# ScalarE order in a forgetting-attention layer: the exponential of two steps on, ahead of the step's PSUM copies

## The chip, the cores and the metric

The kernel runs on one core of one Trainium2 chip. The metric is the device time of one execution in microseconds (us); lower is better. The core has five instruction streams that meet only at semaphores: TensorE (PE; its weight loads are listed apart as PEld), VectorE (DVE), ScalarE (ACT), GpSimd (POOL) and SyncE (SP, which issues DMAs). Each of them takes its instructions in the order in which the program lists them.

## What is computed

The reference is one inference step of a two-layer decoder trunk (width 1024, 16 heads of 64, 4 key heads) for a prompt of 1024 new tokens and 8 sample tokens with a paged past of 2048 tokens. Layer 0 mixes tokens with stick-breaking attention, layer 1 with forgetting attention, and after each mixer stands a convolutional feed-forward block. Only layer 1's mixer is touched here. Cut to what matters:

```python
def forgetting_attention(q, k, v, log_f, q_off):
    cum = lax.cumsum(log_f.astype(jnp.float32), axis=1)
    ...
        z = jnp.einsum('bqngd,bsnd->bngqs', qg, k) * scale
        decay = cum[..., pos][..., None] - cum[..., None, :]
        visible = key_pos[None, :] <= pos[:, None]
        p = jax.nn.softmax(jnp.where(visible, z + decay, -jnp.inf), axis=-1)
        o = jnp.einsum('bngqs,bsnd->bqngd', p.astype(v.dtype), v)
```

## The kernel before

The program runs layer 0's projections and mixer, its feed-forward block, layer 1's projections and mixer, its feed-forward block. `attention(l, first)` is called for both mixers; `fox` is true for layer 1, the softmax layer.

In `attention` the prompt's work is cut into 128 steps `N`: 16 heads of 8 blocks of 128 queries. The blocks of a head are taken in the order 0, 7, 1, 6, 2, 5, 3, 4, so that even steps are narrow (1 to 4 blocks of keys, 128 to 512 columns) and odd steps wide (8, 7, 6, 5 blocks, 1024 down to 640 columns). Two neighbouring steps always have 9 blocks together and form a pair `p`. Below, steps 0 to 7 of a head are meant where a number under 8 stands.

The way of one step through the engines in the softmax layer:

- PE `scores(N)` (L1569, L1572): scores into PSUM, issued three iterations early.
- DVE `read_scores(N)` (L1770, then L1773): adds the decay, writes `rows[N % 4]`, takes the row maximum and negates it (`s_neg`); issued two iterations early.
- ACT `mid(N)` (L1955): the exponential of `rows` in place, with the row sum from an accumulator read; issued two iterations early.
- DVE `invert(N)` (L1778): the reciprocal of the sum; issued one iteration early.
- POOL (L2059): multiplies the row by that reciprocal.
- PE `turn(N)` (L1586): turns the row's 128-wide blocks into one of three PSUM banks (`TB = 3`), four blocks to a bank, called a group.
- ACT and DVE `copy_turned(N)` (L1971 and L1787): copies a group from its bank to `wt`. Groups of turned weights go to ACT and DVE in turn: in each run of four steps, to ACT that of step 0, the second of step 1 and the first of step 3; to DVE the first of step 1, that of step 2 and the second of step 3.
- PE `values(p)` (L1601): value products of the pair, two iterations behind; ACT `store_right` (L1977) and DVE `store_o` (L1793) bring them to SBUF.

The three banks are shared with the sample tokens' work, which is spread over the same iterations. Up to step 60 PE also turns cached keys (`turn_keys`, L1612, copied by ACT at L1984), scores them (`score_keys`, L1629, copied by ACT at L1990) and turns those scores (`turn_scores`, L1638, copied by DVE at L1805). This is called the key stage below. Then follow a softmax over all sample scores, most of it on DVE (the middle stage), and from step 77 on the products with cached values (`sum_values`, L1676, gathered at L1687; the value stage). A group that takes a bank waits until the group three before it has been copied (`bank_free`).

The order on each engine is written out by hand in one loop over `N`. ACT's, before the change, is: `store_right` of an older pair on odd steps; the copy of cached scores; `copy_turned(N)`; `mid(N + 2)`; `copy_keys`; once per head a DMA of the decay row. DVE's is: `invert(N + 1)`, `read_scores(N + 2)`, the copy of turned cached scores, `copy_turned(N)`, the low part of new queries once per head (L1748), `store_o` on odd steps, and the sample tokens' softmax in a few iterations.

Of the kernel before, what the change touches and what calls it, by code (L numbers as in the profile page):

```python
# [30 lines left out]
def trunk_program(nc, x_prompt, x_sample, cache_k, cache_v, cache_logf, state_conv, page_table,  # L31
# [26 lines left out]
    with ctx:  # L58
# [1305 lines left out]
        STEPS = NH * ST  # L1364
# [18 lines left out]
        def attention(l, first):  # L1383


            fox = l == 1
# [79 lines left out]
            def units_at(table, N):  # L1466
                return [u for u, step in enumerate(table) if step == N]
# [26 lines left out]
            def keys_of(N):  # L1494
                return (block_of(N) + 1) * P

            def buffer_of(N):
                return z_ps[block_of(N) // 4]

            def blocks_of(N, g):  # L1500
                j0 = groups[g][0]
                return j0, min(j0 + 4, block_of(N) + 1)

            def wt_columns(N, j0, j1):

                first = block_of(N - 1) + 1 if N % 2 else 0
                return slice((first + j0) * P, (first + j1) * P)
# [8 lines left out]
            def queries_at(N):  # L1516

                h = (N + 3) // ST + 1
                return [h] if (N + 3) % ST == 1 and 2 <= h < NH else []
# [6 lines left out]
            with phase() as block:  # L1526
# [416 lines left out]
                def _(act):  # L1943
                    def load_decay(h):
                        if h >= 2:
                            act.wait_ge(s_read, ST * (h - 1))
                        act.dma_start(ncum[h % 2][:, :], ncum_dram[h:h + 1, :].partition_broadcast(P)).then_inc(s_nc[h % 2], 16)

                    def mid(N):
                        L = keys_of(N)  # L1950
                        z = buffer_of(N)[:, 0:L]
                        if fox:
                            st = stat[:, N % 4, :]
                            act.wait_ge(s_neg, N + 1)
                            nc.scalar.activation(rows[N % ROWS][:, 0:L], rows[N % ROWS][:, 0:L], ACT.Exp, bias=st[:, 1:2],  # L1955
                                                 accum_out=st[:, 2:3]).then_inc(s_mid, 1)
                            return
                        if N >= ROWS:
                            act.wait_ge(s_t, of_step[N - ROWS][-1] + 1)
                        act.wait_ge(s_z, N + 1)  # L1960
                        nc.scalar.activation(rows[N % ROWS][:, 0:L], z, ACT.Sigmoid).then_inc(s_sig, 1)
                        nc.scalar.activation(z, z, ACT.Sigmoid, scale=-1.0).then_inc(s_mid, 1)  # L1962

                    def copy_turned(N):
                        for g in of_step[N]:
                            if groups[g][1] == "act":
                                j0, j1 = blocks_of(N, g)
                                if N >= 4:
                                    act.wait_ge(s_pv, N // 2 - 1)
                                act.wait_ge(s_t, g + 1)  # L1970
                                nc.scalar.activation(wt[N // 2 % 2][:, wt_columns(N, j0, j1)], t_ps[g % TB][:, 0:(j1 - j0) * P], ACT.Copy)\  # L1971
                                    .then_inc(s_ta, 1)

                    def store_right(p):
                        out, right = output(p, 1)
                        act.wait_ge(s_pv, p + 1)
                        nc.scalar.activation(out, right, ACT.Copy).then_inc(s_right, 1)  # L1977

                    def copy_keys(u):
                        g = of_unit[u]  # L1980
                        if u >= 4:
                            act.wait_ge(s_ks, (u - 4) // 2 + 1)
                        act.wait_ge(s_t, g + 1)
                        nc.scalar.activation(kt[u % 4][:, :], t_ps[g % TB][:, :], ACT.Copy).then_inc(s_ta, 1)  # L1984

                    def copy_score_rows(quad):
                        act.wait_ge(s_ks, quad + 1)
                        if quad >= 1:
                            act.wait_ge(s_t, of_quad[quad - 1] + 1)
                        nc.scalar.activation(score_rows[:, :], dec[:, 0:2 * P], ACT.Copy).then_inc(s_rows, 1)  # L1990

                    def soft_plus():
                        wait_copied(act, of_quad[QUADS - 1])
                        act.wait_ge(s_q, 2 * HG - first.HEADS)
                        nc.scalar.preload_act_table_set(EXP_LN_SET)
                        nc.scalar.activation(part[:, :, :, :], score[:, :, :, :], ACT.Abs).then_inc(s_ca, 1)
                        act.wait_ge(s_ca, 1)
                        nc.scalar.activation(part[:, :, :, :], part[:, :, :, :], ACT.Exp, scale=-1.0).then_inc(s_ca, 1)
                        act.wait_ge(s_ca, 2)
                        nc.scalar.activation(part[:, :, :, :], part[:, :, :, :], ACT.Ln, bias=1.0).then_inc(s_ca, 1)  # L2000
                        nc.scalar.preload_act_table_set(SIGMOID_SET)

                    def weigh():
                        act.wait_ge(s_cd, SUMS + (9 if fox else 4))
                        if not fox:
                            nc.scalar.preload_act_table_set(EXP_LN_SET)
                        nc.scalar.activation(score[:, :, :, :], score[:, :, :, :], ACT.Exp).then_inc(s_ca, 1)
                        if not fox:
                            nc.scalar.preload_act_table_set(SIGMOID_SET)
# [6 lines left out]
                    ahead = 2 if fox else 3  # L2016
                    for N in range(STEPS):
                        if N >= 3 and N % 2 == 1:
                            store_right((N - 3) // 2)
                        for quad in units_at(k_scored, N - 1):  # L2020
                            copy_score_rows(quad)
                        copy_turned(N)
                        if N + ahead < STEPS:
                            mid(N + ahead)
                        for u in units_at(k_step, N):
                            copy_keys(u)
                        for h in queries_at(N):
                            if fox:
                                load_decay(h)
                        if not fox and N == SCORED + 1:  # L2030
                            soft_plus()
                        if N == V_FIRST - 1:
                            weigh()
                        if N in (STEPS - 3, STEPS - 2):
                            for p in range(2):
                                out.act_piece(act, 2 * (N - STEPS + 3) + p)
# [92 lines left out]
```

## Time and profile before

| | us |
|---|---|
| median of 3 runs (range) | 2842.54 (2842.41 to 2847.08) |
| profiled execution, its own time | 2844.47 |
| its span, first to last instruction | 2842.7 |
| PE busy / PEld busy in the span | 2702.0 (95%) / 2522.2 (89%) |
| DVE / ACT / POOL busy | 1387.8 (49%) / 932.5 (33%) / 1001.0 (35%) |
| softmax layer's mixer, about | 1586 to 1978 |

The profiled execution lies within the range of the runs. The mean granted TensorE clock is 0.981 of full speed. Shares over the whole span mix two feed-forward stages, in which PE is all but always busy, with two attention stages in which the engines hand work to one another; the change lies in the second attention stage alone, so its rows are taken from there.

### The profile page before, as it was taken

How to read it: one execution, taken by the hardware profiler on the slowest of the kernel's cores; microseconds unless marked ns; L12 is line 12 of the kernel's file. 1: busy time of each engine (PE TensorE's matmuls, PEld its weight loads, DVE VectorE, ACT ScalarE, POOL GpSimd, SP SyncE). 2: the span in 40 equal slices, each digit the busy share in tenths (PEclk: the TensorE clock that was granted, in tenths of full speed). 3: DMA queues.
4: the chain of work that ended last, by engine and by line, in shares of the span. 5: the costliest groups of instructions: out<-in, count | busy, mean ns of one | idle time of the engine just before them, and what ended most of it. 6: DMA issues, size and time to landing. Idle time of an engine off the chain costs nothing. (4 is left out here: it accounts for less than half of the span.)

```text
span 2842.7 us, 49256 instructions
## 1 busy us (share of the span) xinstructions
PE 2702.0 (95%) x18940; PEld 2522.2 (89%) x18940; DVE 1387.8 (49%) x2041; ACT 932.5 (33%) x1425; POOL 1001.0 (35%) x583
## 2 busy tenths in 40 slices
PE   8989978899999999999999899788999999999998
PEld 7977646699999999999999777566999999999998
DVE  3157778754434333333552566866343333333345
ACT  4148766632111211112231466355221211111112
POOL 2136657622222222222221466475222232222221
PEclk9999989999999999999999999899999999999999
DMA  4123304410111111111111343243111111111111
GB/s 154 49 64 98 90 21 116 118 60 31 45 54 49 44 44 44 48 55 45 46 37 52 105 128 104 64 139 111 48 44 57 44 44 44 55 48 44 44 45 68
DMA packets 176335, 185.28 MB, mean 65 GB/s; under 512 B 30326, under 2 KB 165967, under 8 KB 175860
## 3 DMA queue, kind: packets, MB, share of 16 engines
q1 hardware_dynamic: 173580, 172.66, 19.5%
q10 hardware_dynamic: 2448, 9.44, 1.0%
q8 instruction: 97, 1.59, 0.2%
q0 software_dynamic: 144, 1.05, 0.1%
q14 instruction: 66, 0.54, 0.1%
HBM read 173.24 MB, written 10.04 MB: 64 GB/s over the span
## 5 line engine op out<-in xcount | busy, mean ns | idle before, releaser
L484 PE MATMUL psum<-x_hi,w_hi 128*128 128x344 f32 x2688 | 577.1, 323 | 9.0 <-POOL w_lo L535 7.6
L484 PE MATMUL psum<-x_lo,w_hi 128*128 128x344 f32 x2688 | 571.0, 321 | 0.0
L484 PE MATMUL psum<-x_hi,w_lo 128*128 128x344 f32 x2688 | 568.7, 320 | 0.0
L484 PEld LDWEIGHTS psum<-x_hi,w_hi 128*128 128x128 f32 x2688 | 450.7, 189 | 11.3 <-issue 9.7
L484 PEld LDWEIGHTS psum<-x_lo,w_hi 128*128 128x128 f32 x2688 | 455.3, 189 | 0.0
L484 PEld LDWEIGHTS psum<-x_hi,w_lo 128*128 128x128 f32 x2688 | 449.0, 188 | 0.0
L1128 POOL TENSOR_TENSOR act_lo<-gate,act_hi 128x1032 fp32r<-128x1032 f32 x44 | 106.3, 2415 | 705.0 <-ACT act_hi L1086 705.0
L938 POOL TENSOR_TENSOR w_lo<-raw,w_hi 128x2048 fp32r<-128x2048 f32 x44 | 203.4, 4623 | 418.3 <-ACT w_hi L934 418.3
L1141 DVE TENSOR_TENSOR xT<-psum,xT 128x1032 f32<-128x1032 f32 x168 | 206.9, 1232 | 261.4 <-PE psum L484 257.2
L2059 POOL TENSOR_SCALAR rows<-rows,stat 128x128 f32<-128x128 f32 (+7 forms) x128 | 219.4, 1724 | 146.6 <-DVE stat L1778 145.8
L1149 DVE TENSOR_TENSOR a_pad<-psum,rstd 128x1032 f32<-128x1032 f32 x44 | 54.2, 1233 | 384.5 <-PE psum L484 384.5
L1586 PEld LDWEIGHTS psum<-ident,rows 128*128 128x128 f32 x1152 | 129.9, 144 | 117.6 <-issue 52.7
L1586 PE MATMUL psum<-ident,rows 128*128 128x128 f32 x1152 | 187.2, 288 | 42.2 <-POOL rows L2059 31.2
L934 ACT ACTIVATE w_hi<-raw 128x2048 fp32r<-128x2048 f32 x44 | 84.3, 1916 | 414.4 <-DMA raw<-in_ffn_w_b_dram 207.7
L1084 ACT ACTIVATE conv<-conv 128x1032 f32<-128x1032 f32 x44 | 46.9, 1067 | 521.5 <-DVE conv L1172 521.5
L1761 DVE TENSOR_TENSOR_SCAN keep<-psum,skip 128x128 f32<-128x128 f32 (+7 forms) x128 | 173.2, 1354 | 81.9 <-ACT psum L1962 80.0
L484 PE MATMUL psum<-act_hi,down_hi 128*128 128x344 f32 x996 | 211.2, 320 | 0.9 <-DVE xT L1141 0.9
L484 PE MATMUL psum<-act_hi,down_lo 128*128 128x344 f32 x996 | 211.6, 321 | 0.0
L484 PE MATMUL psum<-act_lo,down_hi 128*128 128x344 f32 x996 | 209.6, 319 | 0.0
L2069 POOL TENSOR_TENSOR rows<-rows,keep 128x128 f32<-128x128 f32 (+7 forms) x128 | 154.3, 1206 | 118.2 <-DVE keep L1761 113.9
L1569 PE MATMUL psum<-k_hi,queries 128*128 128x512 f32 (+3 forms) x384 | 157.0, 409 | 27.4 <-DVE keep L1761 22.0
L1601 PE MATMUL psum<-wt,tokv 128*64 128x128 f32 x2304 | 172.7, 285 | 6.6 <-DVE oT L1793 6.0
(252 smaller groups left out, 4179.6 us busy)
## 6 DMA issues: line engine op xcount, KB each, us to landing
kpage<-in_cache_k_dram SPq DMA_DIRECT2D x256, 128.0 KB, 2.0
vpage<-in_cache_v_dram SPq DMA_DIRECT2D x256, 128.0 KB, 2.0
raw<-in_ffn_w_a_dram SPq DMA_DIRECT2D x22, 1024.0 KB, 5.0
raw<-in_ffn_w_b_dram SPq DMA_DIRECT2D x22, 1024.0 KB, 5.0
raw<-in_ffn_w_down_dram SPq DMA_DIRECT2D x22, 1024.0 KB, 4.8
raw<-in_w_qkv_dram SPq DMA_DIRECT2D x10, 1024.0 KB, 5.0
ncum<-ncum_scratch ACTq DMA_DIRECT2D x16, 512.0 KB, 3.9
raw<-in_w_o_dram SPq DMA_DIRECT2D x6, 1024.0 KB, 5.1
```

Source lines behind the costliest of these rows:

```text
L484: last = nc.tensor.matmul(out[:, c, 0:NG], w[:, k, cols], r(k)[:, c * NG:(c + 1) * NG], start=(k == 0 and part == 0), stop=(k == kt - 1 an ...
L934: nc.scalar.activation(dst, src, ACT.Copy).then_inc(self.s_hi, 1)
L938: nc.gpsimd.tensor_tensor(dst, src, hi.bitcast(F32), ALU.subtract).then_inc(self.s_lo, 1)
L1128: nc.gpsimd.tensor_tensor(act_lo[:, m, :], gate[m][:, :], act_hi[:, m, :].bitcast(F32), ALU.subtract).then_inc(s_alo, 1)
L1141: nc.vector.tensor_tensor(thirds(xT[:, t, :]), acc[side][:, :, 0:NG], thirds(xT[:, t, :]), ALU.add).then_inc(s_added, 1)
L1149: nc.vector.tensor_tensor(thirds(a_pad[m][:, 2:2 + TOK]), acc[0][:, :, 0:NG], thirds(rstd[:, :]), ALU.mult).then_inc(s_acopy, 1)
L1569: last = nc.tensor.matmul(out[:, c0:c1], q, keys[:, h // HG % 2, c0:c1], start=(keys is k_hi), stop=(keys is k_lo))
L1586: last = nc.tensor.transpose(t_ps[g % TB][:, (j - j0) * P:(j - j0 + 1) * P], rows[N % ROWS][:, j * P:(j + 1) * P], ident[:, :])
L1601: last = nc.tensor.matmul(o_ps[p % 2][m % 2][:, e * P:(e + 1) * P], tokv[:, j, kv], wt[p % 2][:, wt_columns(2 * p + e, j, j + 1)], start=( ...
L1761: nc.vector.tensor_tensor_scan(backwards(keep[N % PB], SEQ - L, SEQ), backwards(buffer_of(N), 0, L), skip[:, 0:L], 1.0, ALU.mult, ALU.max) ...
L2059: nc.gpsimd.tensor_scalar(rows[N % ROWS][:, 0:L], rows[N % ROWS][:, 0:L], stat[:, N % 4, 3:4], None, ALU.mult).then_inc(s_w, 1)
L2069: nc.gpsimd.tensor_tensor(rows[N % ROWS][:, 0:L], rows[N % ROWS][:, 0:L], keep[N % PB][:, SEQ - L + 1:SEQ + 1], ALU.mult).then_inc(s_w, 1)
```

## The change

In the softmax layer (`fox`) ACT's iteration `N` issues `mid(N + 2)`, the exponential of two steps on, ahead of `copy_turned(N)` instead of behind it. In the other layer the order stays. No instruction is added or taken away, and no other engine's order is touched.

```diff
                         for quad in units_at(k_scored, N - 1):
                             copy_score_rows(quad)
+                        if fox and N + ahead < STEPS:
+                            mid(N + ahead)
                         copy_turned(N)
-                        if N + ahead < STEPS:
+                        if not fox and N + ahead < STEPS:
                             mid(N + ahead)
                         for u in units_at(k_step, N):
                             copy_keys(u)
```

## Rows read from the trace of the kernel before

**Rows 1.** Busy time by stretch: start:end, length, PE, PEld, DVE, ACT, POOL, PEclk, DMA, GB/s.

```profile
1978.30:2842.70 864.40, 856.22 (x5428) 852.28 (x5428) 356.48 (x343) 179.37 (x155) 218.94 (x58) 1.00 0.15 50
...
1640.00:1775.00 135.00, 131.41 (x1255) 103.49 (x1251) 92.22 (x309) 94.33 (x224) 88.74 (x55) 1.00 0.42 111
1775.00:1840.00 65.00, 49.18 (x335) 36.90 (x332) 52.89 (x121) 24.51 (x55) 32.58 (x22) 0.87 0.20 63
1840.00:1972.00 132.00, 113.15 (x1117) 87.21 (x1116) 87.84 (x266) 67.02 (x161) 88.47 (x54) 0.97 0.45 134
```

**Rows 2.** Who waited for whom, 1586 to 1970: us in total, times, longest.

```profile
POOL rows L2059 <- DVE stat L1778: 145.8, 68, 5.8
...
DVE stat L1778 <- ACT rows L1955: 54.3, 76, 2.1
```

**Rows 3.** Timeline, value stage: start, us, instruction, idle before and its releaser.

```profile
1886.52 0.86 PEld L1586 LDWEIGHTS psum<-ident,rows 128*128 128x128 f32 x8 [1.08 <-POOL rows L2059]
...
1887.04 0.15 DVE L1773 TENSOR_SCALAR stat<-stat 128x1 f32<-128x1 f32 x1
...
1887.71 0.60 ACT L1971 ACTIVATE wt<-psum 128x512 f32<-128x512 f32 x1 [2.03 <-PE psum L1586]
...
1888.01 0.42 DVE L1793 TENSOR_TENSOR oT<-psum,oT 64x256 f32<-64x256 f32 x1
1888.20 1.03 ACT L1955 ACTIVATE rows<-rows,stat 128x896 f32<-128x896 f32 x1
...
1889.36 0.16 DVE L1778 RECIPROCAL stat<-stat 128x1 f32<-128x1 f32 x1 [0.94 <-ACT rows L1955]
...
1889.62 3.75 POOL L2059 TENSOR_SCALAR rows<-rows,stat 128x896 f32<-128x896 f32 x2 [2.25 <-DVE stat L1778]
...
1892.19 0.75 PEld L1586 LDWEIGHTS psum<-ident,rows 128*128 128x128 f32 x7 [1.86 <-POOL rows L2059]
```

**Rows 4.** DVE's timeline: the reciprocals of the same head's later wide steps.

```profile
1894.49 0.16 DVE L1778 RECIPROCAL stat<-stat 128x1 f32<-128x1 f32 x1 [0.26 <-ACT rows L1955]
...
1899.20 0.16 DVE L1778 RECIPROCAL stat<-stat 128x1 f32<-128x1 f32 x1 [0.42 <-ACT rows L1955]
...
1904.39 0.16 DVE L1778 RECIPROCAL stat<-stat 128x1 f32<-128x1 f32 x1 [1.03 <-ACT rows L1955]
```

**Rows 5.** Groups by line, 1840 to 1972: busy, mean ns, idle before, releasers.

```profile
L1778 DVE RECIPROCAL stat<-stat 128x1 f32<-128x1 f32 x47 | 7.7, 163 | 22.8 <-ACT rows L1955 22.3
```

**Rows 6.** PEld's waits for POOL, windows 1640:1760, 1780:1840, 1840:1972, in this order.

```profile
PEld psum L1586 <- POOL rows L2059: 4.3, 7, 0.9
...
PEld psum L1586 <- POOL rows L2059: 13.9, 11, 4.1
...
PEld psum L1586 <- POOL rows L2059: 24.5, 24, 2.3
```

**Rows 7.** Timeline, middle stage.

```profile
1812.68 2.40 DVE L1850 TENSOR_TENSOR score<-score,small 128x2176 f32<-128x2176 f32 x1
...
1818.27 0.86 PEld L1586 LDWEIGHTS psum<-ident,rows 128*128 128x128 f32 x8 [4.05 <-POOL rows L2059]
```

**Rows 8.** Timeline, key stage, step 55.

```profile
1707.52 0.39 ACT L1990 ACTIVATE score_rows<-psum 128x256 f32<-128x256 f32 x1
...
1707.80 0.59 ACT L1971 ACTIVATE wt<-psum 128x512 f32<-128x512 f32 x1
...
1708.28 1.15 ACT L1955 ACTIVATE rows<-rows,stat 128x1024 f32<-128x1024 f32 x1
1708.44 0.20 PEld L1638 LDWEIGHTS psum<-ident,score_rows 128*128 128x128 f32 x2 [0.27 <-ACT wt L1971]
```

**Rows 9.** PEld's timeline, value stage, a slow link.

```profile
1930.17 0.86 PEld L1586 LDWEIGHTS psum<-ident,rows 128*128 128x128 f32 x8 [2.27 <-POOL rows L2059]
...
1934.82 0.34 PEld L1569 LDWEIGHTS psum<-k_hi,queries 128*128 128x128 f32 x1
...
1938.88 0.22 PEld L1586 LDWEIGHTS psum<-ident,rows 128*128 128x128 f32 x2 [0.33 <-issue]
```

## Prediction

> **What bounds the kernel now.** I read the busy time by stretch first. Behind the softmax layer's mixer stands a feed-forward stage with PE busy 856.22 of 864.40 us [rows 1]; it begins when the mixer is done and nothing in it waits for the mixer's pace, so what the mixer gains or loses moves the end by as much. Inside the mixer the three stages differ. In the key stage PE is busy 131.41 of 135 us. In the middle stage DVE has the most work, 52.89 of 65 us. In the value stage no engine is full: PE 113.15 of 132, the others 67 to 88 [rows 1]. So the value stage is where a chain of waits should be looked for.
>
> The waits name it: POOL waited 145.8 us for DVE's reciprocal, and DVE 54.3 us, 76 times, for the exponential [rows 2]. How the ring closes is seen in one link of the timeline, from the turn of step 1 to that of step 3 [rows 3]. PE turns step 1 from 1886.52. ACT can copy step 1's second group at 1887.71, and only behind it, at 1888.20, comes the exponential of step 3 (896 columns), though its maximum had been negated at 1887.04 + 0.15 = 1887.19. DVE's reciprocal follows at 1889.36 after 0.94 us of idling for the exponential, POOL's multiply at 1889.62, and PE turns step 3 at 1892.19, after waiting 1.86 us. So a copy that waits for a turn holds the exponential of the turn after next, and the ring is two steps long: 1892.19 - 1886.52 = 5.67 us.
>
> **The change part by part.** Nothing is added or removed. Moved are 126 exponentials, each with its accumulator read, past one or no copy on ACT's queue; no DMA is moved past another.
>
> *Value stage.* In that link the exponential could run from 1887.19. It took 1888.20 to 1889.33 (0.03 before the reciprocal), 1.13 us with its accumulator read, so it would end at 1888.32. DVE, in its own order, has the pair's addition at 1888.01 for 0.42 us ahead of the reciprocal, so the reciprocal comes at about 1888.45 and not 1889.36: 0.91 us earlier, nearly all of the 0.94 that DVE idled [rows 3]. POOL's multiply and the turn follow by the same. I therefore take DVE's idle time ahead of a wide step's reciprocal for what the link can give: 0.94, 0.26, 0.42 and 1.03 on the head's four links [rows 3, 4], together 2.65 us. The window has 47 reciprocals, 5.9 heads [rows 5], so 15.6 us by this count. From above it is bounded by what PE waits for POOL there: 24.5 us in 24 waits [rows 6]. Some of each is PE's own: a turn can start some 0.3 us late where it waits for nobody, as with the 0.33 put down to issue in [rows 9]. At 0.3 each that leaves 24.5 - 7.2 = 17.3 us. From below the gain may be little: the reciprocal still stands behind DVE's own copy of the same turn and the addition, and on the 0.26 link that queue is almost as late as the exponential. I take two thirds of 17.3, that is 11.6 us, because in heads with more value sums PE's own order will end last before the whole wait is gone. Bounds: 4.5 (below, in the second rival) and 17.3.
>
> *Middle stage.* PE waits 13.9 us for POOL [rows 6], but the longest, 4.05 us, follows DVE's subtraction over all sample scores, 2.40 us at 1812.68, which stands ahead of the reciprocal [rows 7]. Here DVE's own work sets the pace. I take 2 us; bounds 0 and 5, about half of what is left of 13.9 without that wait.
>
> *A slow link.* At 1930.17 a turn had waited 2.27 us; the next weight loads of the scores take 0.34 us at 1934.82, and step 3 turns at 1938.88, 8.71 us after step 1 instead of 5.67 [rows 9]. The granted clock over 1840 to 1972 is 0.97, so PE was partly on the lower of its two levels (1.2 and 2.4 GHz), and it came there after a stretch with little work. With shorter waits I expect this to go away: 3 us. Bounds: 0, and 6 if the like happens to the middle stage, whose clock is 0.87 [rows 1].
>
> *Key stage.* Here the change can cost. PE waits only 4.3 us for POOL in 120 us [rows 6], a gain of at most that and a little more over the whole stage: I take 4.3. Against it: the turned cached scores take the bank that a group of step `N` itself held if the step has two groups of weights, one of keys and one of scores. By the tables in the code that is so, with the first group given to ACT, at seven steps: 15, 19, 23, 35, 39, 55, 59. At step 55 ACT copies cached scores from 1707.52, then the group, 1707.80 to 1708.39, and PE turns scores at 1708.44, 0.27 us late [rows 8]. With the exponential (1.15, and its accumulator read: 1.3 us) ahead of the group, the group is done 1.3 us later, and PE with it. That is four times (15, 23, 39, 55) 1.3; in the other three the wide turn is longer and the exponential shorter, and I take 0.7. Sum 5.2 + 2.1 = 7.3 us. Nothing hides it, since PE is full. The stage then loses 3.0 us. Bounds: a gain of 6 if the exponential starts early enough, and a loss of 28 (first rival).
>
> Of this stage the Trainium skill says otherwise. Its page "Perfetto Trace Analysis", section "Identifying the Most-Contended Engine", holds matmul busy time to be a poor measure of how near PE is to its limit and wants the share of weight loads instead. By the row that share is 103.49 of 135, or 77%, and by the rule there is room in a stage that I call full; the third rival says what that would give. By my reading the stage loses 3 us, by the rule it could gain.
>
> *What waits behind.* The exponential now waits for DVE's maximum at the head of ACT's queue, with the step's copies, the key copy and once a head the decay row's DMA behind it. The key copy and the DMA stood behind it before. The copies are wanted by the value products, a whole turn later, and by the bank three groups on; outside the key stage a step brings one or two groups, and these three banks reach back two steps.
>
> *Sum.* 11.6 + 2 + 3 - 3.0 = 13.6 us less. The profiled execution took 2844.47 (span 2842.7 and 1.8 around it), so 2830.9; it lies 1.9 above the median of the runs. For the median: 2842.5 - 13.6 = **2829 us**, 0.5% faster. A change within 0.2%, 5.7 us, can hardly be told from none.
>
> **Rivals.** *First, slower: the banks.* In the key stage the late copies hold not seven turns but every turn of cached scores, 32 of them, by 1 us, the mean of the above: 32 us lost, less 4.3 gained there. With 16.6 gained elsewhere that is 11 us slower, 2854. It decides against the change once the 32 lose more than (16.6 + 4.3) / 32 = 0.65 us each. For it: three banks, some three groups a step there, ACT busy 94 of 135 us [rows 1]. Against it: by the tables the other 25 take the bank of an older step or of a DVE copy. Chance 0.13.
>
> *Second, no difference: DVE takes ACT's place.* The reciprocal is also behind DVE's copy of the same turn and the addition. If all four links give as little as the smallest, some 0.2 us each, the value stage yields 0.8 x 5.9 = 4.7 us, the key stage takes 3.0 of them, and the slow link stays: 2841. For it: the 0.26 link. Against it: the worked link, in which DVE is ready 0.91 us early. Chance 0.17.
>
> *Third, more.* The key stage gives, too, since PE's waits there are partly latency and not work. If the rate of 0.94 us per wide link held for 28 wide steps of its seven heads but for the seven bad ones, 21 x 0.9 = 19 us, less 7.3: 12 gained in place of 3 lost, so 2814. For it: 23% of the stage without a weight load. Against it: only 4.3 us of PE's waits name POOL. This is the rule above as a mechanism here. Chance 0.12.
>
> **How the numbers follow.** My forecast has the remaining 0.58; its own range, by the value stage's 5 to 17 and the other bounds, is 2819 to 2838. The range with at most 2 in 10 left out takes in the second rival and the third but not the first: 2814 to 2843. Faster by over 0.2%: forecast and third rival, and a little of the second, 0.73. Within: most of the second and a little of the forecast, 0.14. Slower: 0.13.
>
> **What would show it.** In the value stage DVE's idle time for the exponential should fall from 22.3 to under 8 us, the wait of the turns for POOL from 24.5 to about 13, and the wide link from 5.67 to about 4.7. In the key stage the wait of the scores' turn (L1638) for ACT's copy should grow to some 7 us. I am wrong if DVE's waits go and PE's don't (second rival), or if the key stage gets longer by more than 15 us (first).

## The result and the profile after

The changed kernel is slower: 2851.83 us, median of 10 runs (2847.79 to 2857.82), against 2844.14 us for the kernel before in the same comparison. The ratio is 1.0029, 95% interval 1.002 to 1.0039: a difference of 0.3%, small but clear of noise. The forecast was 2829 us with a range of 2814 to 2843, so it had the wrong sign and the time is outside the range.

Busy time by stretch of the changed kernel, in the columns of [rows 1]. First comes the feed-forward stage, then the key, middle and value stages:

```profile
1988.60:2853.00 864.40, 856.13 (x5428) 852.19 (x5426) 356.53 (x343) 178.88 (x155) 218.96 (x58) 1.00 0.15 50
1640.00:1785.00 145.00, 134.82 (x1270) 105.04 (x1272) 93.67 (x315) 95.41 (x229) 89.69 (x55) 1.00 0.40 106
1785.00:1850.00 65.00, 49.29 (x337) 36.72 (x332) 52.66 (x120) 25.17 (x55) 32.65 (x22) 0.84 0.19 62
1850.00:1982.00 132.00, 114.06 (x1123) 88.01 (x1122) 86.77 (x267) 69.26 (x161) 88.76 (x54) 0.97 0.45 134
```

The feed-forward stage is what it was. The key stage, with about the same work, takes 145 us and not 135 [rows 1]. For the middle and value stages, windows of the same length as before hold about the same work (in the value stage 1123 matmuls, 1117 before), so the gain forecast for them isn't there.

DVE's reciprocals, one per step, give a finer ruler. The table sets the start of a step's reciprocal against that of the same step in the kernel before, from step 0 on (a minus sign is ahead of the kernel before). It is worked out from the start times in the traces; the other columns are the experiments below.

```
step  after key_only late_only key_noholds key_holds key_swap before_12 after_12 late_12 late_static
  8   +0.4   +0.6     +0.2       +0.3       +0.9      +0.1      -0.2     +0.3     -0.2     +0.1
 24   +3.3   +3.4     +0.2       +1.1       +2.6      +1.9      -0.2     +3.2     -0.2     +0.1
 40   +5.9   +6.0     +0.2       +1.3       +5.2      +2.3      -0.2     +5.8     -0.2     +0.1
 64   +9.5   +9.6     +0.2       +2.4       +7.2      +4.7      -0.2     +9.4     -0.2     +0.1
 76  +10.0  +11.3     -0.5       +3.0       +6.5      +6.5      -0.1     +9.1     -2.0     -0.6
 98   +5.7  +11.7     -6.4       +4.2       +6.4      +6.5      +0.2     +3.2     -6.2     -4.9
104   +8.6  +11.7     -4.4       +4.2       +6.4      +6.5      +0.2     +2.1     -7.4     -6.1
127   +9.3  +12.1     -2.7       +2.0       +7.3      +6.7      -2.6     -1.0    -10.8    -10.1
```

In the changed kernel 9.5 us are lost by step 64. Kernels with the same order as before in the key stage (late_only, before_12, late_12, late_static) lie within 0.2 us of it at step 64, so the differences of the others are clear. The value stage, from step 76, wins back 4.3 us by step 98 and loses 3.6 by the end.

*Key stage.* What PE waited for from 1595 to 1785 in the changed kernel (us in total, times, longest):

```profile
PEld psum L1638 <- ACT wt L1971: 7.6, 8, 1.4
PE psum L1638 <- ACT wt L1971: 5.5, 7, 1.2
...
PEld psum L1586 <- POOL rows L2061: 3.3, 8, 0.4
PE psum L1586 <- ACT wt L1971: 3.2, 7, 0.7
...
PE psum L1612 <- ACT wt L1971: 1.7, 2, 1.2
```

The same in the kernel before, 1595 to 1775:

```profile
PEld psum L1638 <- ACT wt L1971: 0.8, 3, 0.3
...
PEld psum L1612 <- ACT wt L1971: 0.2, 1, 0.2
```

All that the matmuls themselves (PE) waited for there, in the kernel before:

```profile
PE psum L1586 <- POOL rows L2059: 2.4, 6, 0.5
PE psum L1586 <- ACT kt L1984: 0.6, 2, 0.4
PE psum L1586 <- DVE wt L1787: 0.2, 1, 0.2
```

Matmuls now wait for ACT's copy of turned weights: the turned cached scores 5.5 us, the turn of weights 3.2, the turned keys 1.7. That is 10.4 us, and none of these three PE waits is in the kernel before. In exchange PE's wait for POOL is gone: PE's waits are 10.8 us in all against 3.2, so 7.6 of the 9.5 us stand in these rows. One of the places, in the changed kernel's timeline at step 39, the step that [rows 8] shows of before:

```profile
1714.32 0.39 ACT L1990 ACTIVATE score_rows<-psum 128x256 f32<-128x256 f32 x1
...
1714.60 1.14 ACT L1955 ACTIVATE rows<-rows,stat 128x1024 f32<-128x1024 f32 x1
1715.64 0.19 ACT L1955 ACTIVATION_READ_ACCUMULATOR rows<-rows,stat 128x1 f32 x1
1715.73 0.59 ACT L1971 ACTIVATE wt<-psum 128x512 f32<-128x512 f32 x1
...
1716.37 0.20 PEld L1638 LDWEIGHTS psum<-ident,score_rows 128*128 128x128 f32 x2 [1.39 <-ACT wt L1971]
```

The exponential stands between the cached scores and the group; PE waits 1.39 us where it waited 0.27 [rows 8].

*Value stage.* What was waited for from 1850 to 1982 in the changed kernel:

```profile
PEld psum L1586 <- POOL rows L2061: 12.1, 17, 1.4
PEld psum L1676 <- issue: 12.1, 21, 2.5
...
PE psum L1676 <- DMA vpage<-in_cache_v_dram: 8.4, 10, 2.3
DVE stat L1778 <- ACT rows L1955: 7.1, 12, 0.9
```

DVE's wait for the exponential is 7.1 us, from 22.3 [rows 5], and the turns' wait for POOL 12.1, from 24.5 [rows 6]: the ring is shorter. In place of these waits stand waits of the products with cached values (L1676) for their pages; in the kernel before, no matmul of the value stage waits for a page. The pages come by SP's queue. Its cached-value loads, first the kernel before and then the changed kernel (start, us from the first to the last, instruction):

```profile
1798.84 162.69 SPq L1550 DMA_DIRECT2D vpage<-in_cache_v_dram  x128
```

```profile
1808.78 163.41 SPq L1550 DMA_DIRECT2D vpage<-in_cache_v_dram  x128
```

SP's waits from 1780 to 1990 in the changed kernel:

```profile
SPq L1549 <- PE psum L1659: 39.1, 1, 39.1
SPq L1549 <- PE psum L1676: 20.3, 5, 19.2
```

After the wait for the middle stage (39.1 us) SP fills eight slots, waits 19.2 us for the first to come free, and from then on waits 1.1 us in all. (163.41 - 20.3) / 128 = 1.12 us a load: 112 loads follow the first 16, about 125 us, and the value stage cannot end sooner. In the kernel before SP waits 1.2 us behind the first slot:

```profile
SPq L1549 <- PE psum L1676: 20.2, 5, 19.0
```

So its queue was as full, but its pages came in time: the steps and the queue kept about the same pace. What SP spends per load, in the changed kernel (ns, least, median, most):

```profile
L1549 SPq TENSOR_LOAD <-pages x256: 262/268/451, 413.8 to 1971.1; - x128
L1549 SPq FUSED_REGOPS  x256: 152/152/166, 414.1 to 1971.4; - x128
...
L1550 SPq DMA_DIRECT2D vpage<-in_cache_v_dram x256: 332/337/956, 414.5 to 1971.9; - x128
```

The theory, then: (1) in the key stage copies behind an exponential hold banks that PE asks for within the same or the next step; (2) in the value stage the ring did get shorter, but SP's issue of value pages sets the end.

### The profile page after: what moved, and what is told of

Its sections match the earlier page's. It is cut to its first block and busy times, and to the rows that moved or that the text cites. A ratio compares the mean times of both kernels' runs of the same rounds, so it can differ in the third digit from the quotient of the medians.

```text
span 2853.0 us, 49256 instructions
## 1 busy us (share of the span) xinstructions
PE 2703.9 (95%) x18940; PEld 2522.5 (88%) x18940; DVE 1387.0 (49%) x2041; ACT 934.8 (33%) x1425; POOL 1001.9 (35%) x583
## 5 line engine op out<-in xcount | busy, mean ns | idle before, releaser
L484 PEld LDWEIGHTS psum<-x_hi,w_hi 128*128 128x128 f32 x2688 | 450.1, 188 | 12.1 <-issue 9.4
```

What stands on the lines that cost most here:

```text
L484: last = nc.tensor.matmul(out[:, c, 0:NG], w[:, k, cols], r(k)[:, c * NG:(c + 1) * NG], start=(k == 0 and part == 0), stop=(k == kt - 1 an ...
```

## The experiments

### Which stage loses, which gains: late_only and key_only

The diff is against the changed kernel:

```diff
-                        if fox and N + ahead < STEPS:
+                        early = fox and N > 61       # late_only; key_only has N <= 61
+                        if early and N + ahead < STEPS:
                             mid(N + ahead)
                         copy_turned(N)
-                        if not fox and N + ahead < STEPS:
+                        if not early and N + ahead < STEPS:
                             mid(N + ahead)
```

> New order from step 62 on only, the old order in the key stage. Theory (the page issue on SP sets the end of the value stage): the key stage costs nothing, the first value-page load starts as early as in the kernel before, SP then issues its 112 later loads back to back at about 1.13 us each, and the stage ends when it did: 2842 to 2846 us, ratio 0.999 to 1.001; the value stage's steps run ahead of the kernel before by 4 to 6 us up to about step 102 and give it back in waits for value pages. Rival (the value stage's gain was lost only because it started late and in the slow clock): the shorter ring pays in full, 2832 to 2836 us.

> New order up to step 61 only, the old order after it. Theory (the whole loss is made in the key stage, by turns that wait for a bank whose copy now comes after an exponential): about +10 us at step 64, kept to the end because the value stage and the page issue start that much later: 2852 to 2856 us. Rival (the loss is made or kept by the new order in the value stage, the old order would win the delay back): 2843 to 2848 us.

Measured: late_only 2842.17 us against 2843.33, ratio 0.9994 (0.9985 to 1.0003); key_only 2854.83, ratio 1.0039 (1.0026 to 1.0053). Both are as the theory has them. late_only is 6.4 us ahead at step 98 and 2.7 at the end, so a late start isn't what took the gain away; products wait for pages here, too. Its waits from 1840 to 1980:

```profile
PEld psum L1676 <- issue: 14.6, 22, 2.3
...
PE psum L1676 <- DMA vpage<-in_cache_v_dram: 10.6, 11, 2.0
```

### Taking page issue off the path: before_12, late_12, after_12, late_static

Twelve value-page slots instead of eight let SP issue eight more loads while it would wait. The four more lie in the cached log decays:

```diff
-            vpage = [at(f"vpage{j}_{l}", [P, 2, KVD], R1 + j * 2 * KVD * 4) for j in range(V_SLOTS)]
+            vpage = [at(f"vpage{j}_{l}", [P, 2, KVD], R1 + j * 2 * KVD * 4) for j in range(8)]
+            if fox:
+                vpage += [at(f"vpage{8 + j}_{l}", [P, 2, KVD], logf_off + j * 2 * KVD * 4) for j in range(4)]
+            V_SLOTS = len(vpage)
```

before_12 has ACT's order of before, late_12 that of late_only, after_12 that of the change.

> The old order throughout, with twelve value-page slots for eight (the four more lie in the cached log decays, which nothing reads any more by then), so that eight more loads of about 1.13 us, 9 us of issue, fall into the 19 us in which SP waits for the first slot. Theory: in the old order the ring of steps and the page issue end within a few us of each other, so only little is won: 2838 to 2844 us. Rival (the page issue alone sets the old order's end): the whole 9 us, 2833 to 2836 us.

> New order from step 62 on and twelve value-page slots. Theory: with 9 us of issue out of the way the shorter ring pays: 2831 to 2837 us, 8 to 11 us below the kernel before, and below both late_only and before_12; waits for value pages in the value stage fall from 8 us (the changed kernel) to under 2. Rival (the value stage's gain was lost to the clock or to another wait, not to pages): within 2 us of late_only, 2842 to 2846 us.

> The changed kernel (new order throughout) with twelve value-page slots for eight. Theory (two separate effects: about 10 us lost in the key stage, about 11 gained in the value stage once the page issue is out of the way): they cancel, 2841 to 2844 us, 8 to 11 us below the changed kernel, ratio to the kernel before 0.999 to 1.001. Rival (the key stage's delay also eats the slots' gain): 2847 to 2852 us.

Measured: before_12 2842.89 us, ratio 1.0 (0.9991 to 1.0009); late_12 2832.45, ratio 0.9965 (0.9951 to 0.9979); after_12 2841.79, ratio 0.9992 (0.9983 to 1.0001). The slots alone give nothing and the order alone gives nothing, but together they give 10.9 us. With the slots the changed order throughout is level with the kernel before: what the value stage then gives, the key stage has taken. The page waits of late_12 from 1840 to 1980:

```profile
PEld psum L1590 <- POOL rows L2066: 12.3, 18, 1.5
...
PEld psum L1680 <- issue: 3.7, 16, 0.7
...
PE psum L1680 <- DMA vpage<-in_cache_v_dram: 0.8, 2, 0.5
```

(The lines have moved by four: L1680 is the product with cached values.) The 8.4 us of the changed kernel are 0.8 here. SP is still all but full; behind the first slot it waits 1.8 us (1780 to 1990):

```profile
SPq L1553 <- PE psum L1680: 10.7, 7, 8.9
```

late_static has late_only's order and eight slots, but no register load ahead of a value page. It therefore sums other pages for the sample tokens:

```diff
-    pid = sp.value_load(pages[0:1, 2 * u + j:2 * u + j + 1], min_val=0, max_val=POOL - 1)
-    sp.dma_start(vpage[u % V_SLOTS][:, j, :], cache_v[l, bass.ds(pid, 1)]...
+    k = (2 * u + j) % POOL
+    sp.dma_start(vpage[u % V_SLOTS][:, j, :], cache_v[l, k:k + 1]...
```

> New order from step 62 on, eight slots, and the value pages named by constants for entries of the page table (so other pages are summed for the sample tokens): the same bytes by the same number of transfers, but without the register load and its checks ahead of each. Theory (the floor is SP's own instructions, of which the transfer is 0.34 us of 1.13): the pages run ahead and the shorter ring pays, 2831 to 2836 us. Rival (the transfers or their queue set the 1.13 us): unchanged against late_only, 2841 to 2845 us.

Measured: 2832.89 us, ratio 0.9955 (0.994 to 0.997), as the theory has it. The row of its loads, and SP's waits from 1780 to 1990:

```profile
1800.28 143.44 SPq L1555 DMA_DIRECT2D vpage<-in_cache_v_dram  x128
```

```profile
SPq L1555 <- PE psum L1680: 82.6, 28, 27.8
```

SP now waits 82.6 us for free slots; a load costs (143.44 - 82.6) / 128 = 0.48 us. The same bytes by the same number of transfers no longer bind: the floor was SP's own instructions. That it reads other pages isn't the reason: from issue to landing a page took 2.3 us (median), in late_only 2.1.

### Which steps of the key stage: key_noholds, key_holds, key_swap

By the tables in the code, a group that ACT copies has its bank asked for again within its own step at ten steps: the prediction's seven; 21, which turns keys twice and then scores; and 11 and 31, where the second turned keys ask for it.

```diff
+    def holds(N):
+        last = max(of_step[N] + [of_unit[u] for u in units_at(k_step, N)] + [of_quad[q] for q in units_at(k_turned, N)])
+        return any(groups[g][1] == "act" and g + TB <= last for g in of_step[N])
...
+    early = fox and N <= 61 and not holds(N)       # key_noholds; key_holds has holds(N)
```

> New order in the key stage only, but the old order in the ten steps in which a group that ScalarE copies has its bank asked for again within the same step (steps 11, 15, 19, 21, 23, 31, 35, 39, 55, 59); old order from step 62 on. Theory (those ten steps make the loss): at step 64 +1 to +3 us against the kernel before, where the new order at every step made +9.6; 2844 to 2847 us. The step of the prediction with its 4.3 us of gain at the other steps: -4 us, 2839 us. Rival (each later copy costs a little at every step): +6 to +8 us, 2850 us.

> New order in those ten steps of the key stage alone, old order everywhere else. Theory: +7 to +9 us at step 64 by the reciprocals' start times. Rival (spread over every step): +1.5 to +2.5 us.

At step 64 key_holds shows +7.2 us. But 0.9 of it stands at step 8 already, ahead of the first of the ten (11), where its order is that of before; so the ten steps alone make 6.3. The other 52 make +2.4. Together that is 8.7, most of key_only's 9.6. key_noholds took 2847.94 us, a little above the 2844 to 2847 expected, against 2845.36, ratio 1.001 (1.0 to 1.0019); key_holds, run once, 2849.06. The waits of key_holds from 1595 to 1765, and then those of key_noholds:

```profile
PE psum L1638 <- ACT wt L1971: 4.9, 6, 1.2
...
PE psum L1612 <- ACT wt L1971: 1.7, 2, 1.2
```

```profile
PEld psum L1586 <- POOL rows L2067: 4.1, 7, 0.9
...
PE psum L1586 <- ACT wt L1971: 2.9, 7, 0.7
```

So the waits divide as the loss does. The ten steps hold the turned cached scores and keys; the others hold a turn of the step that follows (2.9 us).

key_swap tells the bank from the order: the new order at every key step, but in the ten steps the two groups change engines.

```diff
+    for N in range(STEPS):
+        last = max(...)                            # as in holds
+        if fox and N <= 61 and len(of_step[N]) == 2 and any(groups[g][1] == "act" and g + TB <= last for g in of_step[N]):
+            for g in of_step[N]:
+                groups[g] = (groups[g][0], "dve" if groups[g][1] == "act" else "act")
```

> The new order in the whole key stage, as in key_only, but in the ten steps the two groups change engines: VectorE copies the first, whose bank is asked for again, and ScalarE the second. Theory (it is the bank that waits behind the exponential): TensorE's waits of cached-score and page turns for ScalarE's copies fall from 7.0 and 2.1 us to under 2 (step 21 keeps one), and at step 64 the delay is +2 to +4 us in place of +9.6. Rival (the exponential first disturbs those steps whatever bank is held): +8 to +10 us.

The delay at step 64 is +4.7 us, a little above what was expected and half of key_only's 9.6. The turned cached scores wait for ACT's copy no longer, and the turned keys once, for 0.7 us. The turns of weights wait more, 4.3 us from 1570 to 1750:

```profile
PE psum L1592 <- ACT wt L1977: 4.3, 10, 0.7
...
PE psum L1618 <- ACT wt L1977: 0.7, 1, 0.7
```

So it is the held bank that costs, and ACT's second group, copied late, holds the next step instead; what the exchange of engines does by itself, in the old order, wasn't run. key_swap took 2849.25 us, one run, beside 2841.83 for the kernel before.

### Why the exponential's lead gives nothing there: nolow_old, nolow_noholds, late_12_wide

```diff
-                            for keys in (k_hi, k_lo):
+                            parts = (k_hi,) if fox and N <= 61 else (k_hi, k_lo)
+                            for keys in parts:
```

> The old order; the scores of steps 3 to 61 leave out the product with the low part of the keys, which takes TensorE about 0.45 us a step, some 28 us over the key stage. Theory (TensorE, busy 174.7 of 180 us there, sets the pace of the key stage): -15 to -28 us at step 64. Rival (the ring through exponential and multiply sets it): 0 to -6 us.

> The same without the low parts, with the new order in the key stage but for the ten steps. Theory (the exponential's lead gave nothing in the key stage because TensorE set the pace; with TensorE lighter the ring decides again): 2 to 6 us ahead of nolow_old at step 64, where with the low parts it was 2.4 us behind. Rival (the order itself costs a little per step in the key stage whatever sets the pace): 1 to 4 us behind nolow_old.

Both kernels leave out the product with the low part of the keys up to step 61: they look for a cause and are no versions of the original computation.

Both results are misses for the theory. nolow_old is 9.5 us ahead of the kernel before at step 64, between the two expectations, and nolow_noholds 8.7 us ahead, that is 0.8 us behind nolow_old. They took 2835.24 and 2836.05 us, one run each, beside 2841.83 for the kernel before. PE's busy time from step 0 to step 64 fell by 15.9 us (178.8 to 163.0), not by the 28 expected, and the turns wait for POOL instead; nolow_old, 1570 to 1750:

```profile
PEld psum L1587 <- POOL rows L2060: 16.7, 19, 2.6
...
PE psum L1587 <- POOL rows L2060: 10.1, 12, 2.3
```

nolow_noholds, 1570 to 1750:

```profile
PE psum L1587 <- POOL rows L2068: 6.3, 6, 2.2
...
PE psum L1587 <- ACT wt L1972: 3.8, 8, 0.9
```

So PE alone doesn't set the key stage's pace, and yet an earlier exponential doesn't shorten it. The rows show the exchange: PE's wait for POOL falls by 3.8 us, and turns of weights wait 3.8 us for ACT's copies, which none did in nolow_old.

late_12_wide is late_12 with the new order also at those key steps, outside the ten, whose exponential is widest:

```diff
+    early = fox and (N > 61 or N % ST in (1, ST - 1) and not holds(N))
```

> late_12, and in the key stage the new order too, but only in the steps 8k+1 and 8k+7 (ahead of the exponentials of 896 and of 1024 columns) that are none of the ten. Theory (by the steps of key_noholds the lead of these wide exponentials gave 0.6 to 0.9 us each, and the losses of 0.3 to 1.3 us stood at other steps): 3 to 6 us ahead of the kernel before at step 64, and 2827 to 2831 us. Rival (TensorE's own order in the key stage takes the lead back within the same head): 0 to 1.5 us ahead at step 64, 2831 to 2834 us.

The theory missed, and the rival came nearer: late_12_wide is 1.5 us behind the kernel before at step 64, where the rival had 0 to 1.5 ahead. It took 2833.8 us, ratio 0.9965 (0.9951 to 0.9978), the same as late_12. These two are the fastest versions of the original computation here.

## Why the prediction was wrong, step by step

**The value stage: the mechanism was right, its end was not.** The ring from step 1's turn to step 3's was to shrink from 5.67 to about 4.7 us. By the reciprocals the time from step 81 to step 83 went from 5.99 to 5.09 us, in the changed kernel and in every kernel with the new order there. The prediction's own link, from step 97 to 99, went from 5.99 to 5.57 us in the changed kernel and to 5.20 in late_12. DVE's wait fell under 8 us and the turns' wait for POOL under 13, as forecast (7.6 and 12.3 in late_12, where hardly a product waits for a page). What failed is the step "in the value stage no engine is full": it looked at five engines' busy shares, which leave DMA-issuing instructions out, and not at SP's queue, which behind its first slot issued all but without a pause in both kernels (1.1 and 1.2 us of waits). The shorter ring asked for pages sooner than SP could issue them, and of the 11.6 us next to nothing came: the stage gained 0.6 with the slow link in it, and lost 2.1 outside that link. late_12, after_12 and late_static show the gain once the pages are out of the way: 8.9, 10.1 and 9.4 us from step 76 to 127. The link from step 115 to 117, the slow one, is 1.2, -0.3 and 1.2 of these, so the other links gave 7.6, 10.4 and 8.2 where 11.6 were forecast, inside the bounds of 4.5 and 17.3. In the head of [rows 3, 4], from step 97 to 105, the four links took 21.0 us before and 19.0 in these three: 2.0 us, where DVE's idle time had counted 2.65.

The Trainium skill has this case: its page "Perfetto Trace Analysis", section "What 'DMA-bound' means", names a full sequencer of the issuing engine as a bound beside full DMA engines. The runs agree that SP's queue binds (DMA share 0.45, SP waiting 1.1 us in 112 loads), though the transfer instructions themselves fill only 0.34 of each 1.12 us. Where the page puts such a window down to making descriptors and asks for larger ones, late_static shows that here the register instructions ahead of each transfer were most of it, 1.12 against 0.48 us.

**The slow link.** It went, as forecast: from step 115 to 117 the changed kernel gains 2.7 us on the kernel before. But before_12, with the old order, gains 2.8 there too, so the order isn't shown to be what removed it. The windows (columns of [rows 1]) show PEclk 0.80 there in the kernel before and 1.00 in before_12:

```profile
1935.00:1945.00 10.00, 10.00 (x86) 7.94 (x84) 4.93 (x17) 3.55 (x9) 5.58 (x4) 0.80 0.42 120
```

```profile
1935.00:1945.00 10.00, 9.83 (x99) 7.70 (x99) 6.66 (x23) 5.33 (x15) 7.21 (x5) 1.00 0.43 123
```

after_12, with the new order, has 0.82 in that window and takes 8.5 us for the link, against 8.2 in the kernel before. The link of [rows 9] comes and goes whatever ACT's order; the 3 us of the forecast were not the change's to win.

**The middle stage.** From step 64 to 76 the new order is ahead of the old by 0.8 us (late_only against before), 1.2 (after against key_only) and 1.9 (late_12 against before_12); 2 were forecast. The changed kernel itself shows a loss of 0.5. With the old order there, key_only loses 1.7 and key_holds gains 0.8, so the stage varies by more than a microsecond for reasons that aren't shown; the three pairs lean the forecast's way and don't prove it.

**The key stage: this term was mis-sized, and its error with the missing value stage makes the sign.** Forecast were 7.3 us lost to held turns less 4.3 gained, 3.0 in all; measured were 9.5. The held turns cost 6.3 us (key_holds), near the 7.3, but in part by luck: by the reciprocals, from such a step to four steps on, 11 and 31, which the prediction hadn't named, make 2.0 of it; its seven with step 21 make the other 4.3. The wait of L1638 grew to 7.6 us where "some 7" had been named. (What the prediction calls step 55 in [rows 8] is step 39 by the count of reciprocals; the pattern is the same.) The gain of 4.3 failed, and this is the second step that did. PE's waits for POOL did fall, by PEld's rows from 1595 to 1765 from 6.1 to 2.5 us, but the time went into turns that wait for the copy of the step before: "these three banks reach back two steps" was said of the other stages and was not checked here, where the groups of keys and scores bring them back to one step. The 52 other steps lost 2.4 us where 4.3 were to be gained.

**The rivals.** The first, 2854 us, came nearest in number. Its mechanism did not: 8 turns of cached scores waited, not 32. And most of the miss came from the value stage, whose gain the rival had kept: of the 23.0 us between the forecast (13.6 ahead) and the traces (9.4 behind), 14.0 are the value stage with its slow link, 6.5 the key stage and 2.5 the middle stage. The second, DVE in ACT's place, is out by the shorter link. For the third, no kernel gained by the new order in the key stage, late_12_wide included, which was made for it: the room that the rule on weight loads in the Trainium skill ("Perfetto Trace Analysis", "Identifying the Most-Contended Engine") lets one expect was not to be had by this order.

**The sum, mended.** Key stage +9.5, middle stage +0.5, value stage -0.6 us: +9.4, where the spans differ by 10.3 (2853.0 - 2842.7; in the changed kernel's run step 0 already starts 0.5 later) and the medians by 7.7. The term of two thirds of 17.3 in the prediction is 11.5, not 11.6; that changes nothing.

**Still open:** why the key stage takes back the lead of the exponential even at steps where no bank is held and with PE relieved. That bank waits of the next step take part is shown: 2.9 us in key_noholds, and in nolow_noholds 3.8, just what the wait for POOL gave back. That they are all of it is not; no run gives the turns another bank, which would tell.

## What to carry to other kernels

Before a ring of waits is called the bound of a stage, read the queues that feed it, above all the one that issues its DMAs: issue doesn't count as busy here, and a queue that waits for nobody has nothing left to give. Whether it already holds anybody up is read from the waits for its data: the kernel before, the changed one and late_12 all have such a queue, and their products waited 0, 8.4 and 0.8 us for pages. A shorter ring and an earlier supply can each be worth nothing and together 0.4%, so test them together. An instruction moved ahead of a copy out of PSUM delays whoever takes that bank next; go through the table of banks for every step and not only within the step that was moved.

## What the hardware showed beside this

- A load of 128 KB whose page number comes from a table costs SP 1.12 us of its queue, of which the transfer instruction is 0.34; with the address known ahead it costs 0.48.
- PE was busy 131.41 of 135 us in the key stage [rows 1], and leaving out products that were 15.9 us of its busy time up to step 64 (nolow_old) brought 9.5 us. A share of 97% in these rows doesn't mean that a stage shrinks by all that is taken from PE.
